# One operation for an expert pair's selections, and remainders taken by a minus identity on TensorE and copied by ScalarE

## The chip, the cores and the metric

The kernel runs on one core of a Trainium2 chip. The metric is the device time of one execution in microseconds (us). The engines are TensorE (PE in the profile, its weight loads PEld), VectorE (DVE), ScalarE (ACT), GpSimd (POOL) and SyncE (SP), which issues the large transfers.

## The reference

The input is 256 tokens of width 1024, float32. One layer is a mixing sub-layer (a short gated convolution, a Conformer module and cross-attention, merged by sigmoid gates) and a hierarchical mixture of experts. The change lies in the experts alone:

```python
# top-1 group of 4, then top-2 of its 8 experts, for every token
y = jnp.zeros_like(z)
for e in range(N_EXPERTS):                      # 32
    gate, up = jnp.split(z @ w_gate_up[e], 2, axis=-1)      # 1024 -> 2 x 512
    y = y + combine[..., e:e + 1] * ((jax.nn.silu(gate) * up) @ w_down[e])
return rms_norm(x + y)
```

`combine` is zero but for a token's two experts, so a kernel need only send each expert the tokens that chose it.

## The kernel before

**Precision.** Every large product is made from two parts of each operand. The high part `hi` is the float32 value rounded to the type fp32r by a ScalarE copy; the low part `lo` is the value less its high part, a VectorE subtraction. A weight tile (`raw`) of 2 MB comes in by one transfer of SyncE and is split into two halves of 128x2048; each half gets its `hi` (line 579, ScalarE) and its `lo` (line 933, VectorE). There are four buffers of each (the fourth is called `hi_last`, `lo_last`), so `hi` of a half waits until TensorE has used the half four before it (`half_used`).

**Pairs and steps.** The 32 experts are handled as 16 pairs (expert q with expert q+16). An expert takes 64 slots, a pair 128. One call of `step` on each of TensorE, ScalarE and VectorE handles one pair: 12 halves of weights, eight for gate and up (k = 0 to 7), four for down. Steps overlap. Within step i TensorE's order (line 1357) is: gate_or_up 0 and 1 (each 8 matmuls of 512 columns) | combine of pair i-2 (8 matmuls, lines 1344 to 1351: scatter the pair's output into the sums `Y` by the matrix `put`) | gate_or_up 2, 3 | gather of pair i+1 (48 matmuls with the 0/1 matrix `pick2`, into banks 6 and 7) | gate_or_up 4, 5 | four small matmuls with `pick`, which give each slot's weights and `put` (they raise `slotted`) | gate_or_up 6, 7 | a fold of the gate half | down 8, 9 of pair i-1 | a fold of the up half | down 10, 11 of pair i-1. The down products land in banks 6 and 7 too.

**VectorE's order** (line 1066): `lo` of halves 2 to 7; `xeT_lo` (line 998: the low part of the gathered rows of pair i+1, bank minus `xeT` high part); `slot_weights` (lines 1056 and 1059, wait for `slotted`); `lo` 8, 9; `make_pick` (lines 1006 and 1008, four operations for pair i+2); `lo` 10, 11, 12 (12 and 13 are the next step's halves 0 and 1); the product `h` (line 1091); `lo` 13; `hT_lo` (line 1049); `y_out_lo` (line 1063, two operations: the low part of the output of pair i-1).

**ScalarE's order** (line 619): `hi` 2 to 5; a copy of the gate bank (line 638, waits for gate_or_up 3); `hi` 6, 7; `xeT` high part (line 485, waits for the gather); `hi` 8; `put` (line 648, waits for `slotted` and for VectorE's `comb_slot_made`, line 1059); `hi` 9, 10; a copy of the up bank (line 655); `hi` 11; silu (line 661); `hi` 12, 13; `hT` high part (line 617, waits for `h`); `y_hi` (line 612).

Each engine works its queue in this written order; only semaphores join them. After the last pair TensorE runs one more combine, the four last down halves, and the last combine (lines 1425 to 1435), and the final norm follows.

Of the kernel before, what the change touches and what calls it, by code (L numbers as in the profile page):

```python
# [21 lines left out]
T = 256  # L22
P = 128
KT = D // P
TT = T // P
# [6 lines left out]
E = GROUPS * EPG  # L32
FF = 512
EPS = 1e-6
SLOTS = 64
# [57 lines left out]
def hybrid_moe_kernel(nc, x, mem, w_dense, w_experts, w_route, cols, rows, consts, out):  # L93
    ctx = ExitStack()
    with ctx:
# [3 lines left out]
        def at(name, offset, shape, dt=f32):  # L99
            return nc.alloc_sbuf_tensor_at(name, [P] + shape, dt, offset=base + offset)  # L100
# [42 lines left out]
        S0 = B0 + 32 * KB  # L143
        pick = at("pick", S0, [2, TT, 2 * SLOTS], bf16)
        pick2 = at("pick2", S0 + KB, [2, TT, 2, SLOTS], bf16)
        put = at("put", A0 + 12 * KB, [2, T], r32)
        ident_bf = at("ident_bf", S0 + 2 * KB, [P], bf16)
        fold2 = at("fold2", S0 + 2 * KB + 512, [2, SLOTS])

        part = at("part", S0, [2, T])  # L150
# [59 lines left out]
        fold2_made, gate_folded, up_folded = map(sem, ("fold2_made", "gate_folded", "up_folded"))  # L210
        silu_made, h_made, h_hi, h_lo = map(sem, ("silu_made", "h_made", "h_hi", "h_lo"))
        y_hi_made, y_lo_made, combined = map(sem, ("y_hi_made", "y_lo_made", "combined"))
        sumsq3, out_made, stored = map(sem, ("sumsq3", "out_made", "stored"))
# [174 lines left out]
        def _(act):  # L388
# [216 lines left out]
            expert_hi(0, 0, 3)  # L605
            nc.scalar.activation(ident_bf[:, :], ident, ACT.Copy).then_inc(ident_made, 1)
            expert_xeT(0, 0)

            def y_out(i, used):
# [9 lines left out]
            def step(j, r):  # L619
# [11 lines left out]
                if start:  # L631
                    more(4, 5)
                else:
                    more(2, 3, 4, 5)
                act.wait_ge(half_used, used + 4)
# [11 lines left out]
                act.wait_ge(slotted, i + 1)  # L647
                nc.scalar.activation(put[:, r, :], G0[:, T:2 * T], ACT.Copy).then_inc(put_made, 1)
                more(9)
                if not start:  # L650
# [22 lines left out]
            with act.Fori(1, last_turn + 1) as j:  # L673
                step(j, 0)
                step(j, 1)
            expert_hi(last_turn, 2 * STEP - 4, 2)
            expert_hi(last_turn, 2 * STEP - 4, 3)
# [16 lines left out]
        def _(dve):  # L694
# [306 lines left out]
            def make_pick(par, q):  # L1001

                slots = c_("slot_row")[:, 0:SLOTS].rearrange("p (o s) -> p o s", o=1).to_broadcast([P, 2, SLOTS])
                for t in range(TT):
                    of_slot = rank_tab[:, t, q, 0:2].rearrange("p o (x c) -> p (o x) c", c=1).to_broadcast([P, 2, SLOTS])
                    nc.vector.tensor_tensor(pick2[:, par, t, :, :], slots, of_slot, ALU.is_equal).then_inc(pick_made, 1)
                for t in range(TT):
                    nc.vector.tensor_scalar(pick[:, par, t, :], c_("slot_row"),
                                            rank_tab[:, t, q, 2:3].rearrange("p o x -> p (o x)"), None,
                                            ALU.is_equal).then_inc(pick_made, 1)  # L1010

# [8 lines left out]
            rank4 = rank.rearrange("p t (e x) -> p t e x", x=3)  # L1022
            for x, of in enumerate((member[:, :, 0:PAIRS], member[:, :, PAIRS:E], either)):
                ins = nc.vector.scalar_tensor_tensor(rank4[:, :, :, x], rk, 1.0, of, ALU.add, ALU.mult)
# [41 lines left out]
            def step(j, r):  # L1066
# [11 lines left out]
                else:  # L1078
                    more(2, 3, 4, 5, 6, 7)
                xeT_lo(i + 1, (r + 1) % 2)  # L1080
                slot_weights(i, r)
# [12 lines left out]
                hT_lo(i)  # L1094
                if not start:
                    dve.wait_ge(y_hi_made, i)
                    for g in range(2):
                        y_out_lo(g, DN[g], y_lo_made)

# [24 lines left out]
        def _(pe):  # L1124
# [179 lines left out]
            def gather(i, par):  # L1304

                pe.wait_ge(pick_made, 2 * TT * i + TT)
                for c in range(KT):
                    dst = ps[:, 6 + c // 4, c % 4 * 2 * SLOTS:(c % 4 + 1) * 2 * SLOTS]
                    for k in range(3 * TT):
                        part_, t = k // TT, k % TT  # L1310
                        if isinstance(i, int) and i == 0 and c == 0:
                            pe.wait_ge((z_part0, z_part1, z_part2)[part_], t + 1)
                        last = mm(dst, z_parts[:, part_, t, c * P:(c + 1) * P],
                                  pick2[:, par, t, :, :].rearrange("p x s -> p (x s)"),
                                  start=(k == 0), stop=(k == 3 * TT - 1))
                last.then_inc(gathered, 1)
# [27 lines left out]
            def combine(par):  # L1344

                for t in range(TT):
# [4 lines left out]
                    last.then_inc(combined, 1)  # L1351

            seed(2)
            gather(0, 0)
            seed(3)

            def step(j, r, q):
# [8 lines left out]
                gate_or_up(j, at_half, 1, r)  # L1366
                if not first:
                    pe.wait_ge(put_made, i - 1)
                    pe.wait_ge(y_lo_made, 2 * i - 2)
                    combine(r)  # L1370
                gate_or_up(j, at_half, 2, r)
                gate_or_up(j, at_half, 3, r)
                gather(i + 1, (r + 1) % 2)
# [4 lines left out]
                gate_or_up(j, at_half, 4, r)  # L1378
                gate_or_up(j, at_half, 5, r)

                pe.wait_ge(gate_out, i + 1)
                pe.wait_ge(pick_made, 2 * TT * (i + 1))
                for t in range(TT):
                    if start and t == 0:
                        pe.wait_ge(comb_made, 1)
                        pe.wait_ge(ident_made, 1)
                    mm(G0[:, 0:8], pick[:, r, t, :],
                       comb[:, t, :, :].rearrange("p (x q) k -> p x q k", x=2)[:, :, q, :].rearrange("p x o k -> p x (o k)"),
                       start=(t == 0), stop=(t == TT - 1), skip_group_check=True)
                for t in range(TT):  # L1390
                    last = mm(G0[:, T + t * P:T + (t + 1) * P], pick[:, r, t, :], ident_bf[:, :],
                              start=True, stop=True, skip_group_check=True)
                last.then_inc(slotted, 1)
# [27 lines left out]
            with pe.Fori(1, last_turn + 1) as j:  # L1421
                step(j, 0, bass.ds(j % TURNS * 2, 1))
                step(j, 1, bass.ds(j % TURNS * 2 + 1, 1))

            pe.wait_ge(put_made, 2 * last_turn + 1)
            pe.wait_ge(y_lo_made, 4 * last_turn + 2)
            combine(0)
            pe.wait_ge(silu_made, 2 * last_turn + 2)
            pe.wait_ge(h_made, 2 * last_turn + 2)
            pe.wait_ge(h_lo, 2 * last_turn + 2)  # L1430
            for k in range(4):
                down(last_turn, 2 * STEP - 4, k, k // 2, (G0, G1))
            pe.wait_ge(put_made, 2 * last_turn + 2)
# [56 lines left out]
```

## Times and the profile before

| what | value |
|---|---|
| median of 3 runs | 932.5 us (930.64 to 933.02) |
| profiled execution: its own time / its span | 932.25 us / 930.4 us |
| PE, DVE, ACT busy over the span | 94%, 88%, 67% |
| steps of the expert loop (fold, line 1056) | 16, the first at 423.45 us, the last at 889.51 us |
| `lo` of expert weights (line 933), `lo` and `lo_last` together | 142 + 48, about 2289 ns each |
| `hi` of expert weights (line 579), both kinds | 141 + 48, 1909 ns each |

The expert steps fill half of the span. A timeline row gives an instruction's start and its duration; since an engine starts the next instruction before the last has drained, what an instruction costs its engine is the distance from its start to the next start, and this is a little shorter than its duration. A number in brackets at the end of a row is idle time of the engine just before it, and what ended it. Rows with x2 merge two instructions.

### The profile page before, as it was taken

The page shows a single profiled execution, that of the slowest core. Times are in us where ns is not written, and L with a number is a line of the kernel's source. Part 1 is how long each engine was busy: PE and PEld are TensorE (multiplying, and loading weights), DVE is VectorE, ACT ScalarE, POOL GpSimd, SP SyncE. Part 2 cuts the span into 40 slices and gives each one's busy share as a digit, 9 for nine tenths or more (in the row PEclk, how much of TensorE's full clock was granted, in tenths as well). Part 3 has the DMA queues.
Part 4 walks back from the last instruction along what each step waited for, and adds up shares of the span by engine and source line. Part 5 has one row for each costly group of instructions (what it writes and reads, how often), then busy time and mean ns, then how long its engine had stood idle before and what let it go on. Part 6 is the DMA issues. An engine that isn't in the chain of part 4 may idle for free.

```text
span 930.4 us, 14506 instructions
## 1 busy us (share of the span) xinstructions
PE 873.7 (94%) x5670; PEld 747.8 (80%) x5670; DVE 820.6 (88%) x872; ACT 621.9 (67%) x537; POOL 10.8 (1%) x19
## 2 busy tenths in 40 slices
PE   5999999999999899788999999999999999999975
PEld 5999999999899899567777777777777777777764
DVE  5368999999967867688999999999999999999993
ACT  6563434345454664657887888887888788887882
POOL 0110000000000000020000000000000000000000
PEclk9999999999999999989999999999999999999997
DMA  9853645455342496438999999999999999999921
GB/s 378 373 182 117 230 140 210 153 192 201 122 175 91 182 367 253 172 104 320 384 384 398 408 399 399 385 416 392 400 396 410 396 394 394 406 399 397 397 75 46
DMA packets 20147, 270.64 MB, mean 291 GB/s; under 512 B 2192, under 2 KB 2448, under 8 KB 3856
## 3 DMA queue, kind: packets, MB, share of 16 engines
q1 hardware_dynamic: 19696, 268.59, 73.3%
q10 hardware_dynamic: 416, 1.57, 0.5%
q8 instruction: 24, 0.39, 0.2%
q14 instruction: 11, 0.09, 0.0%
HBM read 269.10 MB, written 1.05 MB: 290 GB/s over the span
## 4 chain that ended last, share of the span: by engine, by line
PE 40%; DVE 31%; issue 18%; ACT 8%; DVEq 1%; DMA 1%; ACTq 0%; SPq 0%
DVE lo L933 10%; PE ps L1154 9%; PE ps L1156 9%; PE ps L1155 9%; DVE lo_last L933 8%; ACT hi L579 7%; PE ps L1325 5%; DVE lo L705 2%; DVE conv L792 2%; PE ps L1169 1%; PE ps L1171 1%; PE ps L1170 1%; DVE y_lo L1063 1%; DVE hT L1049 1%; DVE silu_sb L1091 1%
## 5 line engine op out<-in xcount | busy, mean ns | idle before, releaser
L933 DVE TENSOR_TENSOR lo<-raw,hi 128x2048 fp32r<-128x2048 f32 x142 | 323.6, 2289 | 8.7 <-ACT hi L579 7.8
L579 ACT ACTIVATE hi<-raw 128x2048 fp32r<-128x2048 f32 x141 | 264.3, 1909 | 3.5 <-PE ps L1325 3.5
L1325 PE MATMUL ps<-hi,xeT 128*128 128x512 f32 x384 | 159.1, 414 | 15.7 <-DVE lo L933 11.7
L705 DVE TENSOR_TENSOR lo<-raw,hi 128x2048 fp32r<-128x2048 f32 x62 | 141.8, 2289 | 28.1 <-ACT hi L397 26.7
L1154 PE MATMUL ps<-inA,hi 128*128 128x256 f32 x576 | 164.3, 285 | 1.6 <-DVE lo L705 1.1
L397 ACT ACTIVATE hi<-raw 128x2048 fp32r<-128x2048 f32 x63 | 120.7, 1915 | 63.4 <-PE ps L1156 41.0
L1155 PE MATMUL ps<-inA,hi 128*128 128x256 f32 x576 | 163.0, 283 | 0.0
L1156 PE MATMUL ps<-inA,lo 128*128 128x256 f32 x576 | 163.0, 283 | 0.0
L1325 PE MATMUL ps<-lo,xeT 128*128 128x512 f32 x384 | 151.4, 394 | 0.0
L1154 PEld LDWEIGHTS ps<-inA,hi 128*128 128x128 f32 x576 | 110.6, 192 | 2.6 <-DVE lo L705 2.5
L1325 PEld LDWEIGHTS ps<-hi,xeT 128*128 128x128 f32 x384 | 72.6, 189 | 48.4 <-DVE lo L933 31.8
L1155 PEld LDWEIGHTS ps<-inA,hi 128*128 128x128 f32 x576 | 110.6, 192 | 0.1
L1156 PEld LDWEIGHTS ps<-inA,lo 128*128 128x128 f32 x576 | 110.5, 192 | 0.0
L933 DVE TENSOR_TENSOR lo_last<-raw,hi_last 128x2048 fp32r<-128x2048 f32 x48 | 109.8, 2287 | 0.0
L792 DVE SCALAR_TENSOR_TENSOR conv<-u_sb,col,conv 128x255 f32<-128x255 f32 (+29 forms) x240 | 94.2, 467 | 0.0
L579 ACT ACTIVATE hi_last<-raw 128x2048 fp32r<-128x2048 f32 x48 | 91.6, 1909 | 0.0
L1325 PEld LDWEIGHTS ps<-lo,xeT 128*128 128x128 f32 x384 | 72.8, 190 | 13.4
L1154 PE MATMUL ps<-inB,hi 128*128 128x256 f32 x256 | 72.7, 284 | 0.9 <-DVE lo L705 0.9
L1155 PE MATMUL ps<-inB,hi 128*128 128x256 f32 x256 | 72.4, 283 | 0.0
L1156 PE MATMUL ps<-inB,lo 128*128 128x256 f32 x256 | 72.4, 283 | 0.0
L1339 PE MATMUL ps<-hi,hT 128*128 128x512 f32 x192 | 65.0, 420 | 0.9
L1339 PE MATMUL ps<-lo,hT 128*128 128x512 f32 x192 | 60.1, 394 | 0.0
(215 smaller groups left out, 1228.4 us busy)
## 6 DMA issues: line engine op xcount, KB each, us to landing
raw<-in_w_experts SPq DMA_DIRECT2D x96, 2048.0 KB, 9.8
raw<-in_w_dense SPq DMA_DIRECT2D x29, 2048.0 KB, 7.7
raw<-in_w_dense SPq DMA_DIRECT2D x2, 1024.0 KB, 8.2
x_sb<-in_x SPq DMA_DIRECT2D x1, 1024.0 KB, 4.9
mem_sb<-in_mem SPq DMA_DIRECT2D x1, 1024.0 KB, 15.5
x_again<-in_x ACTq DMA_DIRECT2D x1, 1024.0 KB, 5.0
out<-x SPq DMA_DIRECT2D x2, 512.0 KB, 2.7
ffn_row<-in_rows ACTq DMA_DIRECT2D x1, 512.0 KB, 7.3
```

The source lines that it names most:

```text
L397: return nc.scalar.activation(conv_half(hi, N), raw_half(slot, h), ACT.Copy)
L579: nc.scalar.activation(expert_half(hi, N0), raw_flat(slot, k % 2), ACT.Copy).then_inc(hi_made, 1)
L705: nc.vector.tensor_tensor(conv_half(lo, N), raw_half(slot, h), conv_half(hi, N).bitcast(f32), ALU.subtract).then_inc(lo_made, 1)
L792: nc.vector.scalar_tensor_tensor(conv[:, c, shift:T], u_sb[:, c, 0:T - shift], w, conv[:, c, shift:T], ALU.mult, ALU.add).then_inc(conv_st ...
L933: nc.vector.tensor_tensor(expert_half(lo, N0), raw_flat(expert_slot(m), k % 2), expert_half(hi, N0).bitcast(f32), ALU.subtract).then_inc(l ...
L1049: nc.vector.tensor_tensor(hT[:, :, :, SLOTS:2 * SLOTS], h_sb[:, :, :, :], hT[:, :, :, 0:SLOTS].bitcast(f32), ALU.subtract).then_inc(h_lo, 1)
L1063: nc.vector.tensor_tensor(y_lo[g][:, :], bank, y_hi[:, g * 512:(g + 1) * 512].bitcast(f32), ALU.subtract).then_inc(done, 1)
L1154: mm(dst, w_hi[:, k, c * P:(c + 1) * P], acts[:, 0, k, :], start=(k == 0), stop=False)
L1155: mm(dst, w_hi[:, k, c * P:(c + 1) * P], acts[:, 1, k, :], start=False, stop=False)
L1156: last = mm(dst, w_lo[:, k, c * P:(c + 1) * P], acts[:, 0, k, :], start=False, stop=(k == KT - 1))
L1325: last = mm(dst, xeT[:, par, 4 * (k % 2) + kt, k // 2 % 2, :], expert_half(w, N)[:, kt * 512:(kt + 1) * 512], start=(k % 4 == 0 and kt == ...
L1339: last = mm(DN[g], hT[:, 2 * h + kt, x, :], expert_half(w, N)[:, a:a + 512], start=(x == 0 and h == 0 and kt == 0 and w is hi), stop=(x == ...
```

## The change

1. `make_pick` becomes one VectorE operation over both token tiles and three blocks of 64 slots (first expert, second expert, first again); the separate table `pick` is gone. Where TensorE used `pick` (both experts' tokens in both halves), it now adds two products, with blocks 0 and 1 and with blocks 1 and 2, so four small matmuls become eight.
2. The low part of the gathered rows: TensorE adds minus the high part to the banks (`xeT_remainder`, two matmuls of 512 columns with a minus identity, after gate_or_up 5) and ScalarE copies what is left (`expert_xeT_lo`, after `put`). VectorE's `xeT_lo` is gone from the steps; the call ahead of the first step stays.
3. The low part of the output likewise: `y_remainder` (two matmuls, after gate_or_up 1) and two ScalarE copies (`y_out_lo`, between `hi` 4 and `hi` 5). VectorE's is gone from the steps.
4. The combine moves from behind gate_or_up 1 to behind gate_or_up 3. After the last pair, the first two down halves come ahead of the combine.

```diff
--- before.py
+++ after.py
@@ -141,11 +141,12 @@
-        pick = at("pick", S0, [2, TT, 2 * SLOTS], bf16)
-        pick2 = at("pick2", S0 + KB, [2, TT, 2, SLOTS], bf16)
+        pick2 = at("pick2", S0, [2, TT, 3 * SLOTS], bf16)
+        minus_ident = at("minus_ident", S0 + 4 * KB, [P], r32)
@@ -209,6 +210,7 @@
+        xeT_rest, y_rest = sem("xeT_rest"), sem("y_rest")
@@ -604,7 +606,19 @@
+            nc.scalar.activation(minus_ident[:, :], ident, ACT.Copy, scale=-1.0).then_inc(ident_made, 1)
             expert_xeT(0, 0)
+            def expert_xeT_lo(i, par):
+                act.wait_ge(xeT_rest, i)
+                nc.scalar.activation(xeT[:, par, :, :, SLOTS:2 * SLOTS], gathered_view(), ACT.Copy).then_inc(xeT_made, 1)
+            def y_out_lo(count):
+                act.wait_ge(y_rest, count)
+                for g in range(2):
+                    nc.scalar.activation(y_lo[g][:, :], DN[g], ACT.Copy).then_inc(y_lo_made, 1)
             def y_out(i, used):
@@ -631,7 +645,10 @@
                     more(4, 5)
                 else:
-                    more(2, 3, 4, 5)
+                    more(2, 3, 4)
+                    if not isinstance(j, int):
+                        y_out_lo(i - 1)
+                    more(5)
@@ -646,6 +663,7 @@
+                expert_xeT_lo(i + 1, (r + 1) % 2)
                 more(9)
@@ -673,6 +691,7 @@
+            y_out_lo(2 * last_turn + 1)
@@ -1000,16 +1019,9 @@
-                slots = c_("slot_row")[:, 0:SLOTS].rearrange("p (o s) -> p o s", o=1).to_broadcast([P, 2, SLOTS])
-                for t in range(TT):
-                    of_slot = rank_tab[:, t, q, 0:2].rearrange("p o (x c) -> p (o x) c", c=1).to_broadcast([P, 2, SLOTS])
-                    nc.vector.tensor_tensor(pick2[:, par, t, :, :], slots, of_slot, ALU.is_equal).then_inc(pick_made, 1)
-                for t in range(TT):
-                    nc.vector.tensor_scalar(pick[:, par, t, :], c_("slot_row"),
-                                            rank_tab[:, t, q, 2:3].rearrange("p o x -> p (o x)"), None,
-                                            ALU.is_equal).then_inc(pick_made, 1)
+                slots = c_("slot_row")[:, 0:SLOTS].rearrange("p (t x s) -> p t x s", t=1, x=1).to_broadcast([P, TT, 3, SLOTS])
+                of_slot = rank_tab[:, :, q, :].rearrange("p t o (x c) -> p t (o x) c", c=1).to_broadcast([P, TT, 3, SLOTS])
+                nc.vector.tensor_tensor(pick2[:, par, :, :].rearrange("p t (x s) -> p t x s", s=SLOTS), slots, of_slot, ALU.is_equal).then_inc(pick_made, 1)
@@ -1020,7 +1032,7 @@
-            for x, of in enumerate((member[:, :, 0:PAIRS], member[:, :, PAIRS:E], either)):
+            for x, of in enumerate((member[:, :, 0:PAIRS], member[:, :, PAIRS:E], member[:, :, 0:PAIRS])):
@@ -1077,7 +1089,6 @@
                 else:
-                xeT_lo(i + 1, (r + 1) % 2)
                 slot_weights(i, r)
                 make_pick(r, slice(r + 2, r + 3) if first else bass.ds(2 * j + (r + 2), 1))
@@ -1092,10 +1103,6 @@
                 hT_lo(i)
-                if not start:
-                    dve.wait_ge(y_hi_made, i)
-                    for g in range(2):
-                        y_out_lo(g, DN[g], y_lo_made)
@@ -1303,7 +1310,7 @@
             def gather(i, par):
-                pe.wait_ge(pick_made, 2 * TT * i + TT)
+                pe.wait_ge(pick_made, i + 1)
@@ -1311,8 +1318,8 @@
-                                  pick2[:, par, t, :, :].rearrange("p x s -> p (x s)"),
-                                  start=(k == 0), stop=(k == 3 * TT - 1))
+                                  pick2[:, par, t, 0:2 * SLOTS],
+                                  start=(k == 0 and c % 4 == 0), stop=(k == 3 * TT - 1), skip_group_check=True)
             def gate_or_up(j, at_half, k, par):
@@ -1350,6 +1357,23 @@
+            def y_remainder(count):
+                pe.wait_ge(y_hi_made, count)
+                for g in range(2):
+                    last = mm(DN[g], minus_ident[:, :], y_hi[:, g * 512:(g + 1) * 512], start=False, stop=True,
+                              skip_group_check=True)
+                last.then_inc(y_rest, 1)
+            def xeT_remainder(i, par):
+                pe.wait_ge(xeT_hi, i + 1)
+                for a in range(2):
+                    last = mm(DN[a], minus_ident[:, :],
+                              xeT[:, par, 4 * a:4 * a + 4, :, 0:SLOTS].rearrange("p c x s -> p (c x) s"),
+                              start=False, stop=True, skip_group_check=True)
+                last.then_inc(xeT_rest, 1)
@@ -1365,11 +1389,13 @@
                 gate_or_up(j, at_half, 0, r)
                 gate_or_up(j, at_half, 1, r)
+                    y_remainder(i - 1)
+                gate_or_up(j, at_half, 2, r)
+                gate_or_up(j, at_half, 3, r)
+                if not first:
-                gate_or_up(j, at_half, 2, r)
-                gate_or_up(j, at_half, 3, r)
                 gather(i + 1, (r + 1) % 2)
@@ -1377,19 +1403,26 @@
                 gate_or_up(j, at_half, 4, r)
                 gate_or_up(j, at_half, 5, r)
+                if start:
+                    pe.wait_ge(ident_made, 2)
+                xeT_remainder(i + 1, (r + 1) % 2)
                 pe.wait_ge(gate_out, i + 1)
-                pe.wait_ge(pick_made, 2 * TT * (i + 1))
+                def picked(t, x):
+                    return pick2[:, r, t, x * SLOTS:(x + 2) * SLOTS]
-                    mm(G0[:, 0:8], pick[:, r, t, :],
-                       comb[:, t, :, :].rearrange("p (x q) k -> p x q k", x=2)[:, :, q, :].rearrange("p x o k -> p x (o k)"),
-                       start=(t == 0), stop=(t == TT - 1), skip_group_check=True)
+                    for x in range(2):
+                        mm(G0[:, 0:8], picked(t, x),
+                           comb[:, t, :, :].rearrange("p (x q) k -> p x q k", x=2)[:, :, q, :].rearrange("p x o k -> p x (o k)"),
+                           start=(t == 0 and x == 0), stop=(t == TT - 1 and x == 1), skip_group_check=True)
-                    last = mm(G0[:, T + t * P:T + (t + 1) * P], pick[:, r, t, :], ident_bf[:, :],
-                              start=True, stop=True, skip_group_check=True)
+                    for x in range(2):
+                        last = mm(G0[:, T + t * P:T + (t + 1) * P], picked(t, x), ident_bf[:, :],
+                                  start=(x == 0), stop=(x == 1), skip_group_check=True)
                 last.then_inc(slotted, 1)
                 gate_or_up(j, at_half, 6, r)
                 gate_or_up(j, at_half, 7, r)
@@ -1422,14 +1455,17 @@
+            y_remainder(2 * last_turn + 1)
+            pe.wait_ge(silu_made, 2 * last_turn + 2)
+            pe.wait_ge(h_made, 2 * last_turn + 2)
+            pe.wait_ge(h_lo, 2 * last_turn + 2)
+            down(last_turn, 2 * STEP - 4, 0, 0, (G0, G1))
+            down(last_turn, 2 * STEP - 4, 1, 0, (G0, G1))
-            pe.wait_ge(silu_made, 2 * last_turn + 2)
-            pe.wait_ge(h_made, 2 * last_turn + 2)
-            pe.wait_ge(h_lo, 2 * last_turn + 2)
-            for k in range(4):
-                down(last_turn, 2 * STEP - 4, k, k // 2, (G0, G1))
+            down(last_turn, 2 * STEP - 4, 2, 1, (G0, G1))
+            down(last_turn, 2 * STEP - 4, 3, 1, (G0, G1))
             combine(1)
```

## Rows read from the trace of the kernel before

**Rows 1.** Busy time by stretch: length, then busy us per engine, PE clock, DMA share, GB/s
```profile
434.60:437.60 3.00, 2.99 (x7) 2.42 (x8) 3.00 (x2) 3.00 (x2) 0.00 (x0) 0.50 0.22 93
...
600.00:632.00 32.00, 30.95 (x180) 23.93 (x178) 31.49 (x24) 26.66 (x21) 0.00 (x0) 1.00 0.99 399
```

**Rows 2.** Waits from 500 to 890 us: total us, times, longest
```profile
ACT put L648 <- DVE comb_slot L1059: 18.8, 13, 1.4
...
DVE lo L933 <- ACT hi L579: 3.5, 13, 0.3
```

**Rows 3.** Timeline of DVE in one step: start us, us, engine, line, operation
```profile
604.64 1.22 DVE L998 TENSOR_TENSOR xeT<-ps,xeT 128x1024 fp32r<-128x1024 f32 x1
605.78 0.28 DVE L1056 TENSOR_TENSOR fold<-cst,ps 128x128 f32<-128x128 f32 x1
...
606.04 4.63 DVE L933 TENSOR_TENSOR lo<-raw,hi 128x2048 fp32r<-128x2048 f32 x2
610.59 0.49 DVE L1006 TENSOR_TENSOR pick<-cst,rank_tab 128x128 bf16<-128x128 f32 x2
611.00 0.48 DVE L1008 TENSOR_SCALAR pick<-cst,rank_tab 128x128 bf16<-128x128 f32 x2
611.39 2.29 DVE L933 TENSOR_TENSOR lo<-raw,hi 128x2048 fp32r<-128x2048 f32 x1
...
617.99 0.68 DVE L1091 TENSOR_TENSOR silu_sb<-silu_sb,ps 128x512 f32<-128x512 f32 x1
...
621.39 1.29 DVE L1063 TENSOR_TENSOR y_lo<-ps,y_hi 128x512 fp32r<-128x512 f32 x2
622.59 2.29 DVE L933 TENSOR_TENSOR lo<-raw,hi 128x2048 fp32r<-128x2048 f32 x1
...
631.71 2.29 DVE L933 TENSOR_TENSOR lo<-raw,hi 128x2048 fp32r<-128x2048 f32 x1 [0.22 <-ACT hi L579]
```

**Rows 4.** Timeline of ACT in the same step
```profile
606.16 0.39 ACT L648 ACTIVATE put<-ps 128x256 fp32r<-128x256 f32 x1 [1.45 <-DVE comb_slot L1059]
606.44 3.71 ACT L579 ACTIVATE hi<-raw 128x2048 fp32r<-128x2048 f32 x2
...
618.77 0.64 ACT L617 ACTIVATE hT<-silu_sb 128x512 fp32r<-128x512 f32 x1 [2.15 <-DVE silu_sb L1091]
619.31 1.01 ACT L612 ACTIVATE y_hi<-ps 128x1024 fp32r<-128x1024 f32 x1
620.22 1.90 ACT L579 ACTIVATE hi<-raw 128x2048 fp32r<-128x2048 f32 x1
...
629.77 1.90 ACT L579 ACTIVATE hi<-raw 128x2048 fp32r<-128x2048 f32 x1
```

**Rows 5.** Timeline of PE in the same step
```profile
600.18 0.47 PE L1325 MATMUL ps<-hi,xeT 128*128 128x512 f32 x1
...
604.00 0.27 PE L1391 MATMUL ps<-ident_bf,pick 128*128 128x128 bf16 x2
...
622.90 0.39 PE L1349 MATMUL ps<-y_hi,put 128*128 128x512 f32 x1
...
624.51 0.40 PE L1349 MATMUL ps<-y_lo,put 128*128 128x512 f32 x1
...
627.14 0.50 PE L1325 MATMUL ps<-hi_last,xeT 128*128 128x512 f32 x1
...
631.75 0.47 PE L1325 MATMUL ps<-hi,xeT 128*128 128x512 f32 x1
```

**Rows 6.** DVE, the slot weights of the second pair and of the last
```profile
448.05 0.28 DVE L1056 TENSOR_TENSOR fold<-cst,ps 128x128 f32<-128x128 f32 x1
...
889.51 0.28 DVE L1056 TENSOR_TENSOR fold<-cst,ps 128x128 f32<-128x128 f32 x1
```

**Rows 7.** After the last pair: PE resuming, ACT on the last output
```profile
906.47 0.80 PE L1349 MATMUL ps<-y_hi,put 128*128 128x512 f32 x1 [4.69 <-DVE y_lo L1063]
...
918.61 1.08 ACT L680 ACTIVATE y_hi<-ps 128x512 fp32r<-128x512 f32 x2 [10.96 <-PE ps L1339]
```

## The prediction

> **What bounds the kernel now.** I read the busy time by stretch first, then the waits, then one step's timeline on three engines. In a stretch of 32 us inside the expert loop VectorE is busy 31.49 us, TensorE 30.95, ScalarE 26.66, at full PE clock, and the transfers show a share of 0.99 at 399 GB/s [rows 1]. The reader is to see three resources near full, so busy shares don't decide; the waits do. Between 500 and 890 us VectorE waits 3.5 us in all, for `hi` [rows 2]. ScalarE waits at `put` for VectorE 18.8 us in 13 steps, 1.4 each: ScalarE and TensorE are ahead, and VectorE sets the pace. The period of a step is (889.51 - 448.05)/14 = 31.53 us [rows 6].
>
> How far ahead TensorE is decides this case. In the step shown `slotted` is raised when the last `pick` product ends, 604.00 + 0.27 = 604.27 [rows 5]; VectorE comes to it at 605.78, straight from `xeT_lo` [rows 3]. So the loop through TensorE has a slack of 1.5 us per step, and no more.
>
> **What VectorE loses.** By distances between starts [rows 3]: `xeT_lo` 605.78 - 604.64 = 1.14; the two `y_lo` 622.59 - 621.39 = 1.20; the four selections 611.39 - 610.59 = 0.80. The merged selection has 384 elements. Four of 128 cost 0.20 each, two of 512 cost 0.60 each, so 384 costs 0.20 + 0.40 x 256/384 = 0.47; its bounds are 0.20 (one small one) and 0.80 (nothing saved), and I take 0.47 since it is linear in elements between two rows of the same engine. VectorE has 1.14 + 1.20 + 0.33 = 2.67 us less per step.
>
> The Trainium skill (Perfetto Trace Analysis, section "Optimizing Scalar/DVE Operations") says that when VectorE is saturated, giving some of its work to ScalarE may make sense. By that rule the whole 2.67 us would come back per step, 14 times, some 37 us; it is the second rival below.
>
> **What the others gain.** ScalarE: a copy of 1024 elements out of PSUM costs 620.22 - 619.31 = 0.91 [rows 4] and two of 512 cost about 0.5 each (1.08 together [rows 7]): 1.9 us per step on an engine that is idle 5.3 of 32. TensorE: four matmuls of 512 columns at (624.51 - 622.90)/7 = 0.23 each [rows 5] are 0.92, and four more small products perhaps 0.20 (bounds 0 and 0.5; the pair shown takes 0.27 including its drain). No row shows the minus identity itself; the nearest is the combine with the same shape, 0.23, and at half clock it would be twice that.
>
> **Why this is not a gain.** Everything turns on order. I walk one step of the changed kernel from s, the start of `slot_weights`, to the next s, each time following the operand that comes last.
>
> - ScalarE's `put` waits for the slot weights: s + 0.38 (606.16 - 605.78). `hi` 9 used to follow 0.28 later [rows 4]; now the `xeT` copy of 0.91 lies between. `lo` follows the start of its `hi` by 1.94 (631.71 - 629.77) [rows 3, 4]. `lo` 9 starts at s + 0.38 + 0.28 + 0.91 + 1.94 = s + 3.51. VectorE is free for it at s + 0.26 + 2.20 = 2.46, so it stands 1.05. (Before it stood 0.14: the two merged `lo` last 4.63 [rows 3], against 2.20 + 2.29.)
> - `lo` 9 2.20, selections 0.47, `lo` 10 to 12 6.60 (617.99 - 611.39) [rows 3]: `h` starts at s + 12.78. `hi` 10 to 13 are early enough.
> - ScalarE now holds `hi` 2 back: `h` to `hT` 0.78 (618.77 - 617.99), `hT` to `y_hi` 0.54, `y_hi` to `hi` 2 0.91 [rows 3, 4], then 1.94: `lo` 2 can start 4.17 after `h`. Before, VectorE took 4.60 for it (622.59 - 617.99), because of the two `y_lo`. Without them it is there at 3.40 and stands 0.77. So `lo` 2 starts at s + 16.95.
> - `lo` 2 to the start of gate_or_up 3 on TensorE: 627.14 - 622.59 = 4.55 (two `lo` and the hand-over) [rows 3, 5]. TensorE waits here for `lo` 3; `y_remainder` fits in the pause before gate_or_up 2 and costs nothing. If that pause were gone it would cost 0.46.
> - gate_or_up 3 and the gather: 631.75 - 627.14 = 4.61, and between them now the combine, 8 x 0.23 = 1.84, which stood ahead of gate_or_up 2 before, in a pause. Its inputs (`y_lo` by ScalarE) are there 2 us earlier. Then gate_or_up 4, 5 and the selections to `slotted`: 604.27 - 600.18 = 4.09 [rows 5]. New ahead of `slotted`: `xeT_remainder` 0.46 and the small products 0.20. The `xeT` high part that it waits for is made some 3 us earlier. Hand-over to VectorE: 0.04.
>
> Sum: 3.51 + 2.20 + 0.47 + 6.60 + 4.17 + 4.55 + 4.61 + 1.84 + 4.09 + 0.46 + 0.20 + 0.04 = 32.74 us, against 31.53. Meanwhile VectorE is through with `lo` 7 about 2 us before `slotted` and stands there. What was queued behind its wait is the same as before (`lo` 8 and all that follows), but the wait now comes last. Of the 2.67 us saved nothing reaches the end: 1.05 - 0.14 is stood off at `lo` 9, 0.77 at `lo` 2, about 2 us at `slotted`.
>
> With its lower bounds for what no row shows (selections 0.20, small products 0, minus identity 0) the sum is 31.8; with the upper (0.80, 0.5, 0.92) 33.8. I take 32.74 with 0.35 either way, since most of it is read from rows of the same operations.
>
> **Ends.** From the second pair's slot weights to the last pair's there are 14 such periods: 14 x (32.74 - 31.53) = +16.9. Ahead of them there is no `y_lo` and no combine; VectorE loses the 1.14 in front of `slot_weights`, TensorE's 1.5 us of lead is cut by 0.66, and with 0.1 from the first pair I take -0.9. The minus identity is made while ScalarE waits for the first gather, at no cost. After the last pair TensorE stood 4.69 until 906.47 (s + 16.96), then did 8 + 32 matmuls by 918.61 [rows 6, 7]. Now the first down halves start once `hT_lo` is done, s + 12.78 + 0.60 + 2.20 + 0.69 = 16.3, so 0.6 earlier; the two remainder products start at 15.1 and end the pause earlier, and of the 2.9 us that the 40 matmuls lose against 40 x 0.23 about 1.1 goes. -1.7.
>
> Sum against the profiled execution's own 932.25 (span 930.4 and 1.85 around it): 932.25 - 0.9 + 16.9 - 1.7 = 946.55. The median is 0.25 higher than that execution, so 946.8 us.
>
> **Rivals.**
> 1. *Only part of the standing counts* (ring shorter than walked): if `lo` 2 does not wait, 31.97 per step, 932.5 + 6.2 - 2.6 = 936; if instead `lo` 9 does not wait more than before, 31.84, 934. For: small overlaps that I can't see; against: both waits are sums of rows. Chance 0.10.
> 2. *VectorE's saving arrives whole*: 31.53 - 2.67 per step, 932.5 - 37.4 - 2.6 = 892. For: it never idles now. Against: the slack at `slotted` is 1.5 us, less than what is put in its way. 0.05.
> 3. *Both waits of `lo` hidden, only the loop through `slotted` stays*: 32.74 - 0.90 - 0.77 = 31.07, 932.5 - 6.4 - 2.6 = 923. This is the other side of the forecast: TensorE's combine and remainder (2.5 us) just outweighed by what VectorE loses after `slotted` (1.53) and the slack (1.5). It decides if ScalarE reaches `hi` 9 and `hi` 2 0.9 and 0.8 us earlier than its written order allows. 0.05.
> 4. *Memory is the floor*: six loads of 2.10 MB at 399 GB/s are 31.5 us, just the period [rows 1], and nothing would move it: 930 to 934. Against: ScalarE never waits for a load in the loop. 0.03.
> 5. *The clock falls*: TensorE's pauses grow to about 0.9 before gate_or_up 1 and 1.1 before gate_or_up 2. After a pause of 2 us in the second step the granted clock was 0.50 for 3 us [rows 1], the 1.2 GHz level. If that came each step, eight matmuls of gate_or_up 3 take twice as long, about 1.6 more: 946.8 + 22 = 969. 0.05. The Trainium skill (TensorE: Matmul & The Clock Gate, section "What's actually happening") says that an idle TensorE is put back to half clock and needs sustained work to leave it; by it the price would be this rival's 22 us, and this trace shows such a fall only after the long pause.
>
> **How the numbers follow.** Forecast 0.72, own range 941 to 952 (14 x 0.35 = 4.9). A change within 0.3%, 2.8 us, can't be told from none. Faster: rivals 2 and 3, 0.10. Same: rival 4 and the low end of rival 1, 0.05. Slower: 0.85. The range of 8 in 10 adds most of rival 1: 935 to 953.
>
> **What would show it.** Distance between slot-weight operations (line with `fold`) 32.7 and not 31.5; VectorE idle before `lo` 9 about 1.0, before `lo` 2 about 0.8, both ended by `hi`, and about 2 before the slot weights, ended by TensorE's `pick` product; one selection of some 0.55 us duration; ScalarE still waiting at `put`. VectorE's busy share in the loop falls to some 88%. The forecast is wrong if VectorE shows no wait for `slotted`, or if TensorE's clock in the loop leaves 1.00.

## The result, and the profile after

The changed kernel takes 946.73 us (median of 4 runs, 944.6 to 947.85) against 932.76 for the kernel before: a ratio of 1.0152 with a 95% interval of 1.0128 to 1.0176, so 14 us slower, where 946.8 had been forecast. The page of the profiled execution (946.46 us, span 944.7):

```profile
span 944.7 us, 14628 instructions
...
PE 879.3 (93%) x5796; PEld 761.4 (81%) x5796; DVE 781.2 (83%) x772; ACT 654.4 (69%) x584; POOL 11.0 (1%) x19
```

The same line of the page before:

```profile
PE 873.7 (94%) x5670; PEld 747.8 (80%) x5670; DVE 820.6 (88%) x872; ACT 621.9 (67%) x537; POOL 10.8 (1%) x19
```

VectorE is busy 781.2 us instead of 820.6, 39 us less: the work did go. The stretch that [rows 1] show of before, now (columns as there):

```profile
600.00:632.00 32.00, 30.10 (x178) 23.89 (x177) 27.99 (x18) 27.50 (x23) 0.00 (x0) 1.00 0.96 382
```

VectorE fell from 31.49 to 27.99 of 32 us, ScalarE rose from 26.66 to 27.50, TensorE fell a little. No engine is full any more, and the step is longer. The waits between 500 and 890 us (total, times, longest) say where VectorE now stands:

```profile
DVE fold L1068 <- PE ps L1424: 25.3, 12, 2.1
DVE lo L952 <- ACT hi L581: 22.7, 36, 1.0
```

VectorE waits 25.3 us in 12 steps for TensorE's selections (2.1 each), and 22.7 us for `hi`; before, it waited 3.5 us in all, for `hi` alone [rows 2]. The step on VectorE, where [rows 3] show the one before:

```profile
605.33 2.29 DVE L952 TENSOR_TENSOR lo_last<-raw,hi_last 128x2048 fp32r<-128x2048 f32 x1
609.73 0.29 DVE L1068 TENSOR_TENSOR fold<-cst,ps 128x128 f32<-128x128 f32 x1 [2.11 <-PE ps L1424]
...
610.01 2.28 DVE L952 TENSOR_TENSOR lo<-raw,hi 128x2048 fp32r<-128x2048 f32 x1
613.26 2.29 DVE L952 TENSOR_TENSOR lo<-raw,hi 128x2048 fp32r<-128x2048 f32 x1 [0.97 <-ACT hi L581]
615.47 0.55 DVE L1024 TENSOR_TENSOR pick<-cst,rank_tab 128x384 bf16<-128x384 f32 x1
615.94 2.28 DVE L952 TENSOR_TENSOR lo<-raw,hi 128x2048 fp32r<-128x2048 f32 x1
...
622.54 0.68 DVE L1102 TENSOR_TENSOR silu_sb<-silu_sb,ps 128x512 f32<-128x512 f32 x1
...
626.70 2.29 DVE L952 TENSOR_TENSOR lo<-raw,hi 128x2048 fp32r<-128x2048 f32 x1 [0.67 <-ACT hi L581]
```

Three idle times stand in it: 2.11 us ahead of the slot weights, 0.97 ahead of `lo` 9 and 0.67 ahead of `lo` 2. The single selection of 384 elements costs 615.94 - 615.47 = 0.47. ScalarE in the same step, for [rows 4]:

```profile
610.12 0.38 ACT L665 ACTIVATE put<-ps 128x256 fp32r<-128x256 f32 x1 [1.10 <-DVE comb_slot L1071]
610.40 1.02 ACT L615 ACTIVATE xeT<-ps 128x1024 fp32r<-128x1024 f32 x1
611.31 3.71 ACT L581 ACTIVATE hi<-raw 128x2048 fp32r<-128x2048 f32 x2
...
623.32 0.63 ACT L631 ACTIVATE hT<-silu_sb 128x512 fp32r<-128x512 f32 x1 [1.82 <-DVE silu_sb L1102]
...
624.76 1.90 ACT L581 ACTIVATE hi<-raw 128x2048 fp32r<-128x2048 f32 x1
```

Behind `put` the `xeT` copy takes 0.91 us before `hi` 9 starts at 611.31. From `h` (622.54) to `hT` are 0.78, from `hT` to `hi` 2 (624.76) 1.44, and `lo` 2 follows at 626.70. TensorE, for [rows 5]:

```profile
604.98 0.47 PE L1332 MATMUL ps<-hi,xeT 128*128 128x512 f32 x1
...
608.74 0.61 PE L1372 MATMUL ps<-xeT,minus_ident 128*128 128x512 f32 x2
609.19 0.26 PE L1419 MATMUL ps<-comb,pick 128*128 x4
609.31 0.38 PE L1424 MATMUL ps<-ident_bf,pick 128*128 128x128 bf16 x4
...
627.43 0.62 PE L1364 MATMUL ps<-y_hi,minus_ident 128*128 128x512 f32 x2
629.05 0.50 PE L1332 MATMUL ps<-hi,xeT 128*128 128x512 f32 x1 [1.00 <-DVE lo L952]
...
631.25 0.50 PE L1332 MATMUL ps<-hi_last,xeT 128*128 128x512 f32 x1
```

Gate_or_up 4 and 5 start at 604.98, `xeT_remainder` at 608.74, the last small product ends at 609.31 + 0.38 = 609.69, and VectorE goes on at 609.73. `y_remainder` (627.43) stands in a pause: TensorE still idles 1.00 us after it.

### The profile page after: what moved, and what is told of

It reads as the page before. It is cut to its first block, busy times and chain, and to the rows that moved or that the text cites. A ratio compares the mean times of both kernels' runs of the same rounds, so it can differ in the third digit from the quotient of the medians.

```text
span 944.7 us, 14628 instructions
## 1 busy us (share of the span) xinstructions
PE 879.3 (93%) x5796; PEld 761.4 (81%) x5796; DVE 781.2 (83%) x772; ACT 654.4 (69%) x584; POOL 11.0 (1%) x19
## 3 DMA queue, kind: packets, MB, share of 16 engines
HBM read 269.10 MB, written 1.05 MB: 286 GB/s over the span
## 4 chain that ended last, share of the span: by engine, by line
PE 54%; DVE 23%; issue 11%; ACT 10%; DMA 1%; DVEq 0%; ACTq 0%; SPq 0%
PE ps L1332 11%; PE ps L1161 9%; PE ps L1163 9%; PE ps L1162 9%; DVE lo L952 7%; DVE lo_last L952 6%; ACT hi L581 6%; PE ps L1320 5%; PE ps L1356 3%; DVE lo L724 2%; ACT xeT L615 2%; DVE conv L811 2%; PE ps L1176 1%; PE ps L1178 1%; PE ps L1177 1%
```

## The experiments

The step below is the distance of slot-weight operations from the second pair to the sixteenth, over 14. The 16 steps fill the second half of the kernel. The edits change the steps, and with them the first and the last pair; a whole time therefore holds the 14 steps and what the ends gave or took. Each diff is against the changed kernel unless the text says otherwise, and `...` stands for lines left out.

| kernel | step, us | expected | time, us | ratio to before (95%) |
|---|---|---|---|---|
| before | 31.53 | | 932.8 | |
| changed | 32.73 | 32.74 | 946.7 | 1.0152 (1.0128 to 1.0176) |
| e1 copy behind `hi` 9 | 32.09 | 31.82 | 937.6 | 1.0062 (1.0038 to 1.0085) |
| e2 `hi` 2 early | 31.93 | 31.96 to 32.05 | 937.4 | 1.0062 (1.0038 to 1.0086) |
| e3 both | 31.34 | 31.05 | 925.6 | 0.9938 (0.9914 to 0.9962) |
| e4 rows' low part on VectorE | 31.48 | 31.36 | 926.9 | 0.9944 (0.9929 to 0.9959) |
| e5 more work in TensorE's pause | 32.71 | 32.73 | 947.3 | 1.0157 (1.0132 to 1.0181) |
| e6 the same work ahead of `slotted` | 33.15 | 33.19 | 954.2 | 1.0235 (1.0210 to 1.0261) |
| e7 output's low part on VectorE | 34.00 | 33.2 | 965.9 | 1.0369 (1.0347 to 1.0391) |
| e8 selection alone | 31.20 | 31.20 | 926.2 | 0.9940 (0.9920 to 0.9960) |
| e9 e8 with the combine moved | 32.30 | 31.8 or 33.0 | 940.0 | 1.0077 (1.0054 to 1.0100) |
| e10 best | 30.58 | 30.57 | 915.3 | 0.9817 (0.9801 to 0.9833) |

**e1, the copy behind `hi` 9** (the changed kernel, ScalarE):

```diff
+                more(9)
                 expert_xeT_lo(i + 1, (r + 1) % 2)
-                more(9)
                 if not start:
                     more(10)
```

> The changed kernel with one edit on ScalarE: the copy of the gathered rows' remainder stands behind hi 9 and no longer ahead of it. Theory A (order: one loop through ScalarE's hi 9, ScalarE's hi 2 and TensorE's selections sets the step): lo 9 starts 0.91 us earlier after the slot weights, the step falls from 32.73 to 31.82 us, 14 steps give -12.7, so about 934 us; VectorE's wait before lo 9 falls from 0.97 to about 0.14. Theory B (total work of ScalarE and TensorE sets the step): the same instructions are there, so the step stays at 32.7 and the time at 946 to 947. A third (the gap at hi 9 is taken up by the wait at slotted): VectorE's wait for slotted grows by 0.9 and the time stays.

937.6 us: 9 of the 12.7 us forecast. The instructions are the same and only their order differs, so theory B is out; VectorE's wait for `slotted` did not grow (2.10 us in the step at 608.43), so the third is out too. The step falls by 0.64, not 0.91, for a reason that VectorE's timeline shows:

```profile
613.26 0.55 DVE L1024 TENSOR_TENSOR pick<-cst,rank_tab 128x384 bf16<-128x384 f32 x1
613.76 2.29 DVE L952 TENSOR_TENSOR lo<-raw,hi 128x2048 fp32r<-128x2048 f32 x1
616.14 2.29 DVE L952 TENSOR_TENSOR lo_last<-raw,hi_last 128x2048 fp32r<-128x2048 f32 x1
618.43 2.29 DVE L952 TENSOR_TENSOR lo<-raw,hi 128x2048 fp32r<-128x2048 f32 x1
```

`lo` 10 comes 0.50 after the selection and not 0.47, `lo` 11 comes 2.38 after `lo` 10, `lo` 12 2.29 after that, where 2.20 is the price. ScalarE's `hi` 10, 11 and 12 in the same step:

```profile
611.82 1.92 ACT L581 ACTIVATE hi<-raw 128x2048 fp32r<-128x2048 f32 x1
...
614.18 1.93 ACT L581 ACTIVATE hi_last<-raw 128x2048 fp32r<-128x2048 f32 x1
...
616.46 3.74 ACT L581 ACTIVATE hi<-raw 128x2048 fp32r<-128x2048 f32 x2
```

Each `lo` starts 1.94 to 1.97 us after its `hi`, which is the 1.94 of a `lo` that waited for its `hi` in the prediction. So ScalarE, with the copy between `hi` 9 and `hi` 10, is just too late for the next three, 0.3 us together.

**e2, `hi` 2 early**:

```diff
-                    more(2, 3, 4)
+                    if isinstance(j, int):
+                        more(2)
+                    more(3, 4)
...
-                    more(12, 13)
+                    more(12, 13, 14)
                     act.wait_ge(half_used, used + 12)
...
             y_out_lo(2 * last_turn + 1)
-            expert_hi(last_turn, 2 * STEP - 4, 2)
```

> The changed kernel with hi 2 of the next step issued by ScalarE right behind hi 13, ahead of the wait for h. Theory A: VectorE's 0.67 to 0.77 us wait before lo 2 goes, the step falls to about 31.96 to 32.05 us, time about 936 to 937. Theory B (total work): no change, 946 to 947. If hT is held up by hi 2 by more than 0.1 us, the gain is smaller by that.

937.4 us and a step of 31.93. The wait ahead of `lo` 2 is gone; it follows the low part of `hT` at once:

```profile
622.48 0.68 DVE L1062 TENSOR_TENSOR hT<-silu_sb,hT 128x512 fp32r<-128x512 f32 x1
623.08 2.28 DVE L953 TENSOR_TENSOR lo<-raw,hi 128x2048 fp32r<-128x2048 f32 x1
```

**e3, both** (the two edits above in one kernel):

> Both reorderings of ScalarE together, no work taken away from any engine. Theory A: they are links of one loop and add up: step 32.73 - 0.91 - 0.77 = 31.05 us, time about 923; what is left is the loop through slotted with combine and remainder in it. Theory B (total work): 946 to 947. A mixed theory (another loop takes over once one link is shortened): the time lies with the better of the two single ones, about 934, and VectorE shows a new wait.

925.6 us. The single gains in the step were 0.64 and 0.80, the sum of them 1.44; in one kernel they give 1.39. They add, as two links of one loop do. The step is 0.29 longer than forecast: the three late `hi` of e1 are late here too (the `lo` start 0.50, 2.38 and 2.29 apart as there). Not one instruction less than the changed kernel, and 21 us faster.

**e4, the rows' low part on VectorE** (part 2 undone):

```diff
+                xeT_lo(i + 1, (r + 1) % 2)
                 slot_weights(i, r)
...
-                expert_xeT_lo(i + 1, (r + 1) % 2)
                 more(9)
...
-                if start:
-                    pe.wait_ge(ident_made, 2)
-                xeT_remainder(i + 1, (r + 1) % 2)
```

> Part 2 of the change undone: VectorE takes the low part of the gathered rows again (ahead of the slot weights), TensorE has no xeT_remainder and ScalarE no copy of it. VectorE gets 1.14 us of work more per step. Theory A: that work fits into the 2.1 us that VectorE waits for slotted, and 0.91 (copy ahead of hi 9) and 0.46 (two matmuls ahead of the selections) leave the loop: step 31.36 us, time about 927. Rival (VectorE's work sets the step, as in the kernel before): the step grows by 1.14 to 33.9, about 963.

926.9 us: VectorE has 1.14 us more to do per step, and the kernel is 20 us faster. Waits (500 to 890 us):

```profile
ACT hT L631 <- PE ps L1346: 23.6, 12, 2.0
...
DVE fold L1067 <- PE ps L1421: 6.7, 13, 0.5
```

Of the wait for `slotted` 0.5 is left. The step is 0.12 above the forecast since ScalarE's `hT` now waits for down 11, not for `h`: in the step at 604.92 it starts 617.75 - 616.82 = 0.93 after `h` and not 0.78, and `hi` 2 and `lo` 2 come later by it.

**e5 and e6, the same two matmuls in two places.** In e5 `y_remainder` is issued twice, in e6 `xeT_remainder`; what this does to the low parts is said in the expectations.

```diff
 # e5, y_remainder (called with times=2 in the step)
-                for g in range(2):
+                for g in range(2 * times):
+                    g = g % 2
 # e6, xeT_remainder
-                for a in range(2):
+                for a in range(4):
+                    a = a % 2
```

> The changed kernel with TensorE's y_remainder issued twice (its two matmuls become four; the low part of the output is then wrong by the high part). The extra 0.46 us stand in TensorE's 1.0 us pause ahead of gate_or_up 2. Theory A: no change, 32.73 us per step, 946 to 947. Theory B (TensorE's total work counts): +0.46 per step, +6.4, about 953.

> The changed kernel with xeT_remainder issued twice (two matmuls more, the low part of the gathered rows is then wrong by the high part), ahead of the selections. Theory A: this place is on the loop, +0.46 per step: 33.19 us, about +6.5 to +7, 953 to 954. Rival (VectorE's wait for slotted is only a symptom and the pace comes from ScalarE): no change, 946 to 947. Same extra work as in the run that puts it after gate_or_up 1, so the two together tell place from amount.

In the pause they cost nothing that can be measured (32.71 against 32.73); ahead of `slotted` 0.42 per step, and 7.4 us in all (5.9 of it in the 14 steps). VectorE's wait in e6:

```profile
DVE fold L1068 <- PE ps L1425: 30.6, 12, 2.6
```

It grew from 25.3 to 30.6 over 12 steps, 0.44 each, close to the 0.46 of two matmuls.

**e7, the output's low part on VectorE** (part 3 undone, the combine left where the change put it):

```diff
                 hT_lo(i)
+                if not start:
+                    dve.wait_ge(y_hi_made, i)
+                    for g in range(2):
+                        y_out_lo(g, DN[g], y_lo_made)
...
-                if not first:
-                    y_remainder(i - 1)
...
-                    more(2, 3, 4)
-                    if not isinstance(j, int):
-                        y_out_lo(i - 1)
-                    more(5)
+                    more(2, 3, 4, 5)
```

> Part 3 of the change undone but for the place of the combine: VectorE takes the low part of the output again behind hT_lo (1.20 us), TensorE has no y_remainder, ScalarE no y copies. Theory A: VectorE reaches lo 2 at 4.60 us after h where ScalarE had let it start at 4.07 to 4.17; the step grows by about 0.45 to 33.2 us, time about 953. Rival (the 1.20 us come back in full): +1.20, 963. Rival (ScalarE relieved of 1 us per step, so faster): below 946.

965.9 us, 13 more than forecast, and the number happens to be near the first rival's 963. But the steps are of two kinds: 4 of the 14 take 33.13 us, as forecast, and 10 take 34.32 to 34.39. Two stretches of 3 us around TensorE's restart ahead of gate_or_up 2, of a long step and of a short one (columns as in [rows 1]; the PE clock is the third number from the end), and the two restarts:

```profile
635.00:638.00 3.00, 3.00 (x8) 2.31 (x9) 3.00 (x2) 2.43 (x2) 0.00 (x0) 0.52 0.99 415
...
703.00:706.00 3.00, 2.38 (x9) 1.69 (x10) 3.00 (x3) 3.00 (x2) 0.00 (x0) 1.00 0.93 388
```

```profile
634.85 0.59 PE L1332 MATMUL ps<-hi,xeT 128*128 128x512 f32 x1 [1.89 <-DVE lo L948]
...
703.53 0.50 PE L1332 MATMUL ps<-hi,xeT 128*128 128x512 f32 x1 [1.89 <-DVE lo L948]
```

In the long step the granted clock is 0.52 over the 3 us, all but wholly at the 1.2 GHz level, behind a pause of 1.89 us; in the short one it stays at 1.00 behind a pause as long. So the extra 1.2 us is the clock, not VectorE's 1.20 coming back.

**e8, the selection alone** (parts 2 and 3 undone as in e4 and e7, and the combine at its old place, which is the part shown):

```diff
                 gate_or_up(j, at_half, 1, r)
+                if not first:
+                    pe.wait_ge(put_made, i - 1)
+                    pe.wait_ge(y_lo_made, 2 * i - 2)
+                    combine(r)
                 gate_or_up(j, at_half, 2, r)
```

> Part 1 alone: one selection operation and eight small products, all else as in the kernel before (low parts on VectorE, combine behind gate_or_up 1). Theory A: VectorE sets the step here and is 0.33 us shorter; TensorE's lead at slotted, 1.5 us, is cut to about 1.0 and still hides the four extra products: step 31.20 us, -4.6 and 0.3 at the start, about 928. Rival (the extra products or a merged operation with a broadcast operand cost what they save): 932 to 933.

926.2 us, step 31.20: the merged operation is worth its 0.33 us, and the four extra products are hidden.

**e9, the combine moved alone** (e8 without the diff just above):

> The selection-only kernel (step 31.20 us, 926.2 us) with one edit: the combine stands behind gate_or_up 3 as in the change, and no longer ahead of gate_or_up 2. Theory A: 1.84 us move from a pause into the way from lo 3 to slotted; TensorE's lead there was 1.3, so the loop through slotted sets the step at 2.60 + 2.21 + 0.47 + 6.60 + 4.60 + 4.55 + 4.61 + 1.84 + 4.09 + 0.20 = 31.77 us, +0.6 per step, about 934. On top of it TensorE's pause ahead of gate_or_up 2 grows to 1.9 us, as in the run with the output's low part on VectorE, where the granted clock fell in most steps: with such a fall a step takes 1.2 more, 33.0, and the time comes to 946 to 950. I expect the fall in most steps: about 948. Rival (the move is neutral, since the same work is done): 926.

940.0 us. Eight steps take 31.75 to 31.81 (31.77 forecast), six 32.99 to 33.01. TensorE's restart in one of each, and the 3 us behind it:

```profile
628.44 0.50 PE L1332 MATMUL ps<-hi,xeT 128*128 128x512 f32 x1 [1.89 <-DVE lo L947]
...
660.22 0.50 PE L1332 MATMUL ps<-hi,xeT 128*128 128x512 f32 x1 [1.89 <-DVE lo L947]
```

```profile
628.40:631.40 3.00, 2.87 (x11) 2.10 (x12) 3.00 (x2) 2.78 (x2) 0.00 (x0) 1.00 0.98 421
660.20:663.20 3.00, 2.98 (x9) 2.35 (x10) 3.00 (x2) 2.75 (x2) 0.00 (x0) 0.71 1.02 437
```

The pauses are equal, 1.89 us. After one the clock stays at 1.00, after the other it falls (0.71 over the stretch; 1.00 in its first microsecond, 0.50 in its last). I had expected it in most steps; it came in fewer than half, so the time was missed by 8 us while both kinds of step were met.

**e10, the version that the runs point to** (the edits of e2 and e4):

> The version that the runs point to: merged selection, output's low part by minus identity and ScalarE copies, combine behind gate_or_up 3, all as in the change; but the gathered rows' low part stays on VectorE (in its wait for slotted), and hi 2 is issued ahead of the wait for h. Theory A: the step is the loop through slotted without ScalarE's two links: 2.60 + 2.21 + 0.47 + 6.60 to h, 3.40 to lo 2, 4.55 + 4.61 + 1.84 + 4.09 + 0.16 + 0.04 = 30.57 us; 14 steps give -13.4 against the kernel before, with the start and the end about 917 to 919 us. Rival (the loads: six of 2 MB at 400 GB/s are 31.4 us per step): no less than about 926 to 930. Rival (ScalarE's hT waits for down 11 and gives the loop a new link): step 31.4, about 927, as in the run that puts the rows back alone.

915.3 us, 1.8% faster than the kernel before (interval 1.7 to 2.0%) and 31 us less than the changed one. The step is as forecast (30.58 for 30.57); the time is 2 to 4 us under the 917 to 919 forecast, which lies at the ends. A stretch of the loop, and VectorE's waits between 500 and 870 us:

```profile
600.00:632.00 32.00, 31.46 (x186) 25.39 (x185) 31.19 (x19) 28.79 (x22) 0.00 (x0) 1.00 1.00 417
```

```profile
DVE fold L1068 <- PE ps L1422: 6.2, 12, 0.5
...
DVE lo L952 <- ACT hi L581: 3.1, 13, 0.3
```

The transfers move 417 GB/s in this stretch, against 399 [rows 1], and six loads of 2.10 MB in 30.58 us are 412: the share of 0.99 before was no limit at this pace, and the rival with memory as the floor is out. Against e3 the step is 0.76 shorter; the copy behind `hi` 9 (0.3) and the two products ahead of `slotted` (0.46) are what e10 lacks, which gives the same.

## Why the prediction was right

**The loop, term by term** (forecast, then the rows of after). Slot weights to `lo` 9: 3.51, 613.26 - 609.73 = 3.53. `lo` 9 to `h`: 9.27, 622.54 - 613.26 = 9.28. `h` to `lo` 2: 4.17, 626.70 - 622.54 = 4.16. `lo` 2 to gate_or_up 3: 4.55, 631.25 - 626.70 = 4.55. Gate_or_up 4 and 5 to the slot weights, `xeT_remainder` and eight products included: 4.79, 609.73 - 604.98 = 4.75. Between them stand gate_or_up 3, the combine and the gather, 6.45 forecast. Sum 32.74 forecast, 32.73 measured; the single steps take 32.68 to 32.74.

**What was left standing.** Forecast 1.05, 0.77 and about 2 us of waits on VectorE; found 0.97, 0.67 and 2.11 in the rows (a wait is shorter in the idle column than by start distances). e1 and e2 take the first two away one by one, e3 shows that they add, e4 and e6 show that the third is TensorE's way to `slotted`, and e5 that it is the place of TensorE's work and not its amount. No step of the loop's sum failed. One margin beside it was misread: I had the `xeT` high part made some 3 us before `xeT_remainder` needs it; in the changed kernel it is 2.5 (605.21 + 1.02 against 608.74), and in the trace of before its place would have left 1.0. It was enough.

**The rivals.** That VectorE's saving arrives whole (892) is out by the result. That the loop would be shorter (934, 936, 923) is out by the period; these three numbers describe e1, e2 and e3 rather well (937.6, 937.4, 925.6), where the waits were in fact removed. Memory as the floor is out by e10. The clock's fall did not come in the loop (pauses of 0.69 and 1.00):

```profile
440.00:900.00 460.00, 433.86 (x2550) 344.28 (x2547) 405.53 (x241) 398.39 (x311) 0.00 (x0) 1.00 0.97 386
```

But it does happen: e7 and e9 have it, at 1.2 us per step where I had put 1.6.

**The terms of the ends were mis-sized, and their sum is right by luck.** Ahead of the loop I took -0.9; the second pair's slot weights came at 446.07, 1.98 earlier than in [rows 6]:

```profile
446.07 0.29 DVE L1068 TENSOR_TENSOR fold<-cst,ps 128x128 f32<-128x128 f32 x1 [0.29 <-PE ps L1424]
```

Of this, 0.83 was already there at the first pair's slot weights (422.62 against 423.45), and can't be put down to the change: in the ten kernels of the experiments that operation starts anywhere between 422.30 and 425.10. From the first pair to the second it took 23.45 us instead of 24.60, 1.15 less. In that stretch 0.72 is lost up to the first pair's `h`, since `lo` 9 waits there too (0.97); I had counted 0.1. Another 1.11 is won behind TensorE's pause, by the clock, which I had left out. TensorE's pause ahead of gate_or_up 2 was 2.12 us before and the clock then stood at 0.50 [rows 1]; now it was 1.60 and it stayed at 1.00:

```profile
434.50 0.51 PE L1332 MATMUL ps<-hi,xeT 128*128 128x512 f32 x1 [1.60 <-DVE lo L952]
```

```profile
434.50:437.50 3.00, 2.93 (x11) 2.10 (x12) 3.00 (x2) 3.00 (x2) 0.00 (x0) 1.00 0.28 115
```

Behind it VectorE waited 1.35 us for a `hi` before, and 0.23 now (the first row is of the kernel before):

```profile
442.50 2.29 DVE L933 TENSOR_TENSOR lo<-raw,hi 128x2048 fp32r<-128x2048 f32 x1 [1.35 <-ACT hi L579]
```

```profile
441.29 2.29 DVE L952 TENSOR_TENSOR lo<-raw,hi 128x2048 fp32r<-128x2048 f32 x1 [0.23 <-ACT hi L581]
```

The missing `xeT_lo`, less the new wait for `slotted`, gives the other 0.77.

Behind the loop I took -1.7; the last pair's slot weights are 14.73 us later than before and the span 14.3 longer, so it was -0.4. TensorE stood 2.33 us ahead of its last `y_remainder`,

```profile
919.42 1.22 PE L1364 MATMUL ps<-y_hi,minus_ident 128*128 128x512 f32 x2 [2.33 <-ACT y_hi L626]
```

```profile
919.40:925.00 5.60, 5.45 (x12) 3.86 (x13) 2.54 (x3) 4.32 (x4) 0.00 (x0) 0.50 0.00 0
```

and ran that (two matmuls in 1.22 us) and the first down halves at half clock, longer than I had allowed. Sum of the ends: -2.4 measured, -2.6 forecast. That the time came within 0.1 us of the forecast is therefore chance; what was right is the loop.

**What the runs don't settle.** Parts 1, 3 and 4 together are worth 0.05 us per step as they stand in e4 (31.48 against 31.53), and part 1 alone is better (e8, 31.20); with `hi` 2 early the three give 30.58 (e10). Part 1 with `hi` 2 early, without the rest, was not run. Whether the combine could stand earlier and win the rest of the 1.84 us was not tried.

## What to carry to other kernels

Before work is moved off the busiest engine, read by how much each other engine is ahead of it, at the point where they meet: here TensorE led by 1.5 us per step, 2.5 us were put in its way, and the 2.7 us taken from VectorE were stood off in three waits. What an added instruction costs is decided by what is queued behind it on its engine: the same ScalarE copy costs 0.9 us ahead of `hi` 9 and 0.3 behind it, the same two matmuls 0.4 or nothing. And a conversion that needs no news should be issued before the wait for news (e2: one `hi` ahead of the wait for `h`, 9 us).

## What the runs showed that I had not expected

TensorE's clock does not answer a given pause in a given way. After pauses of 1.00 and 1.60 us (changed kernel) it stayed at the 2.4 GHz level; after 2.12 (before) and 2.33 (changed, near its end) it was at 1.2 GHz. But the length of the pause alone does not tell. Near the end of the kernel before it stayed at 1.00 after a longer pause than the 2.12:

```profile
920.74 0.47 PE L1349 MATMUL ps<-y_hi,put 128*128 128x512 f32 x1 [2.17 <-DVE y_lo L1063]
```

```profile
920.70:921.70 1.00, 0.96 (x4) 0.86 (x5) 0.00 (x0) 0.50 (x2) 0.00 (x0) 1.00 0.00 0
```

At the end of e4 it went to 0.50 about 1 us behind a pause of only 1.63 us, with another of 0.47 following. After 1.86 to 1.90 us it fell in 10 of 14 steps of e7 and in 6 of 14 of e9, there from the third step on in every other one, with equal pauses and equal work. A fall in a step of e7 or e9 cost 1.2 us each time. What decides between the two the runs do not show.
